# Sample cross attention on VectorE passes or on TensorE column groups

## What was changed

The samples' products move to TensorE. Each product has one block of 32 stationary columns, mostly zero, with one sample's query (or probabilities) in its own column, and keys or values as the 256 moving columns. Its result goes to one of four groups of 32 partitions of PSUM bank 7. The four heads' scores accumulate there, so that one softmax over 128 partitions serves all samples and heads. Two transposes turn the probabilities, one strided copy lays them out, and the values are multiplied in the same way. The host lays keys and values out for this. Six of the eight value loads have buffers that do not wait for the key ring in the old order: three go to the space of x_hi and x_lo. The softmax's normalising multiply of the prompt moves from ACT and POOL to DVE. The masks that POOL made for spreading rows are gone, and two memsets take their place.

```diff
-        def s_scores_dve(i):
-            for n in (2 * i, 2 * i + 1):
...
-                        ins = nc.vector.tensor_tensor_reduce(keys, keys, query, 1.0, 0.0,
-                                                             ALU.mult, ALU.add, att_c[:, 0, at:at + 1])
+        def s_row(n, q):
+            return ps[QUAD * q:QUAD * (q + 1), 7 * BANK:7 * BANK + MEM]
+        def s_out(n, q):
+            return ps[QUAD * q:QUAD * (q + 1), 7 * BANK + MEM:7 * BANK + 2 * MEM]
+        def qm_dve(i):
...
+            tiles = (qx_a if i < 2 else qx_b)[:, 2 * (i % 2):2 * (i % 2) + 2, :]
+            for half in range(2):
+                n = 2 * i + half
+                ins = nc.vector.tensor_copy(qm[:, n, :, :, n], tiles[:, :, 4 * half:4 * half + 4])
+            ins.then_inc(qm_done, 1)
+        def s_scores_pe(i):
+            nc.tensor.wait_ge(qm_done, i + 1)
             for n in (2 * i, 2 * i + 1):
+                nc.tensor.wait_ge(cache_loaded[n % 3], 16 * (n // 3 + 1))
+                for d in range(2):
+                    for q in range(4):
+                        mm = nc.tensor.matmul(s_row(n, q), qm[:, n, d, q, :],
+                                              cache[:, n % 3, (q * 2 + d) * MEM:(q * 2 + d + 1) * MEM],
+                                              start=n == 0 and d == 0, stop=n == 7 and d == 1)
+                mm.then_inc(cache_used, 1)
         def xq_pe():
             def after(j):
-                if j >= 2:
-                    (q_spread_pe if j % 2 else q_rows_pe)(j // 2 - 1)
+                if j >= 3 and j % 2:
+                    s_scores_pe(j // 2 - 1)
...
-        def probs_pool(c):
...
             p = v4(att_p[:, c % 2, :])
-            nc.gpsimd.tensor_tensor(p, p, inv.unsqueeze(2).to_broadcast([P, XH, MEM]), ALU.mult).then_inc(pr_done, 1)
+            nc.vector.tensor_tensor(p, p, inv.unsqueeze(2).to_broadcast([P, XH, MEM]), ALU.mult).then_inc(pr_done, 1)
...
+        def load_v(n):
+            to, landed, _ = v_at(n)
+            if 3 <= n < 6:
+                nc.gpsimd.wait_ge(cache_used, n + 3)
+            if n >= 6:
+                nc.gpsimd.wait_ge(v_used, n - 5)
+            nc.gpsimd.dma_start(to, A["cache"][NS + n]).then_inc(landed, 16)
...
-        def s_values_dve(b):
...
+        def pm_dve():
+            nc.vector.wait_ge(p_turned, 1)
...
+            nc.vector.tensor_copy(out, source).then_inc(pm_done, 1)
+        def s_values_pe(n):
+            values, landed, times = v_at(n)
+            if n == 0:
+                nc.tensor.wait_ge(pm_done, 1)
+            nc.tensor.wait_ge(landed, 16 * times)
+            for m in range(MT):
+                for q in range(4):
+                    mm = nc.tensor.matmul(s_out(n, q), pm_cols(n, m, q),
+                                          values[:, (q * MT + m) * MEM:(q * MT + m + 1) * MEM],
+                                          start=n == 0 and m == 0, stop=n == 7 and m == 1)
+            mm.then_inc(v_used, 1)
         def att_pe():
             score_pe(0)
-            q_rows_pe(XH - 1)
+            s_scores_pe(XH - 1)
             score_pe(1)
-            q_spread_pe(XH - 1)
             score_pe(2)
-            s_softmax_pe()
+            p_turn_pe()
             turn_pe(0)
             score_pe(3)
             turn_pe(1)
-            s_spread_pe(0)
+            s_values_pe(0)
+            s_values_pe(1)
             turn_pe(2)
-            s_spread_pe(1)
+            s_values_pe(2)
+            s_values_pe(3)
             turn_pe(3)
             for n in range(8):
-                if n < 6:
-                    s_spread_pe(n + 2)
                 o_pe(n)
+                if n < 4:
+                    s_values_pe(n + 4)
+                if n == 5:
+                    so_turn_pe()
             nc.tensor.wait_ge(so_lo, 1)
         def att_dve():
             softmax_dve(0)
-            q_rows_dve(XH - 1)
+            s_max_dve()
             probs_dve(0)
+            s_probs_dve()
             softmax_dve(1)
-            s_scores_dve(XH - 1)
             softmax_dve(2)
-            s_max_dve()
+            pm_dve()
             probs_dve(1)
...
-            for b in range(2, NS):
-                s_values_dve(b)
-                o_dve(b - 2)
-            o_dve(NS - 2)
+            for n in range(6):
+                o_dve(n)
             so_dve()
-            o_dve(NS - 1)
+            o_dve(6)
+            o_dve(7)
```

More of the change, by code:

```diff
@@ L62 @@
 RAW = 2
+QUAD = 32
+PM_COLS = 8 * 257
 GAMMA = [float(np.exp(np.log1p(-np.exp2(np.float64(-5.0 - h))))) for h in range(HR)]
@@ L186, in build @@
         h = sb("h", [P, DT, T])
-        x_hi = sb("x_hi", [P, DT, T], F32R)
-        x_lo = sb("x_lo", [P, DT, T], F32R)
+        x_part = ExitStack()
+        x_hi = sb("x_hi", [P, DT, T], F32R, x_part)
+        x_lo = sb("x_lo", [P, DT, T], F32R, x_part)
+        x_part.close()
+        v_part = ExitStack()
+        v_early = sb("v_early", [P, 3, 2048], F32, v_part)
+        pm = sb("pm", [P, PM_COLS], F32, v_part)
+        v_part.close()
+        sb("hold_x", [P, 2 * DT * T], F32)
         w_raw = [sb(f"w_raw{i}", [P, KH * P]) for i in range(RAW)]
@@ L239, in build @@
                                          [("qx_b", [P, 4, T])], [("ob_hi", [P, 4, T])])
[L242 to L246, removed]
+        g_t, ret_lo, qm, att_0 = region("g", HT4, [("g_t", [P, HR, T])],
+                                                   [("ret_lo", [P, HR, T])],
+                                                   [("qm", [P, 8, 2, 4, QUAD])],
+                                                   [("att_0", [P, XH, SEQ])])
         z_t, ssd_lo, att_1 = region("z", HT4, [("z_t", [P, 4, T])], [("ssd_lo", [P, 4, T])],
@@ L270, in build @@
                          [("ret_hi", [P, HR, T])],
-                         [("cache", [P, 3, 2048]), ("s_rows", [NS * XH, MEM]), ("s_stat", [NS * XH, 4])],
+                         [("cache", [P, 3, 2048]), ("s_rows", [P, MEM]), ("s_stat", [P, 4])],
                          [("y_out", [P, DT, T])])
@@ L289, in build @@
         att_s = sb("att_s", [P, 2, 3 * XH], F32, mix)
-        att_c = sb("att_c", [P, 2, 4 * NS * 2], F32, mix)
         def chunk(c):
@@ L325, in build @@
         inv_hi, inv_lo = inv_parts[0:HR, :], inv_parts[LOW:LOW + HR, :]
-        pick_r = flat(x_hi)[0:LOW + NS * XH, 0:NS * XH * P].rearrange("p (r c) -> p r c", r=NS * XH)
-        sr = flat(x_lo)[0:LOW + NS * XH, 0:MEM]
         mix.close()
@@ L1730, in build @@
         picks_made = sem("picks_made")
[L1731 to L1735, removed]
+        qm_done = sem("qm_done")
         smx_done = sem("smx_done")
@@ L1738, in build @@
         spr_done = sem("spr_done")
-        sr_hi_done = sem("sr_hi_done")
-        sr_lo_done = sem("sr_lo_done")
-        ab_done = sem("ab_done")
+        p_turned = sem("p_turned")
+        pm_done = sem("pm_done")
+        v_loaded = [sem(f"v_loaded{i}") for i in range(3)]
+        v_used = sem("v_used")
+        so_rows = sem("so_rows")
+        so_turned = sem("so_turned")
         so_hi = sem("so_hi")
@@ L1744, in build @@
         W_XQ, W_XO = STAGES["xq"], STAGES["xo"]
-        NROW = NS * XH
-        def q_rows_pe(i):
-            for pr in range(2):
[L1753 to L1784, removed]
@@ L1786, in s_scores_dve @@
-        def s_scores_dve(i):
-            for n in (2 * i, 2 * i + 1):
[L1789 to L1795, removed]
-                        ins = nc.vector.tensor_tensor_reduce(keys, keys, query, 1.0, 0.0,
-                                                             ALU.mult, ALU.add, att_c[:, 0, at:at + 1])
-                ins.then_inc(cache_used, 1)
+        def s_row(n, q):
+            return ps[QUAD * q:QUAD * (q + 1), 7 * BANK:7 * BANK + MEM]
@@ new lines, in s_out @@
+        def s_out(n, q):
+            return ps[QUAD * q:QUAD * (q + 1), 7 * BANK + MEM:7 * BANK + 2 * MEM]
+        def qm_dve(i):
+            if i == 0:
+                nc.vector.wait_ge(picks_made, 1)
+            for pr in range(2):
+                nc.vector.wait_ge(pair_free[pr], W_XQ.freed + i + 1)
+            tiles = (qx_a if i < 2 else qx_b)[:, 2 * (i % 2):2 * (i % 2) + 2, :]
[3 more added lines that the diff above has]
+            ins.then_inc(qm_done, 1)
@@ L1810, in xq_act @@
                 ahead(unit_hi, W_XQ, j // RING, j % RING)
-                if j >= 2 and j % 2 == 0:
-                    q_rows_act(j // 2 - 1)
         def xq_dve():
@@ L1819, in xq_dve @@
                 ahead(unit_lo, W_XQ, j // RING, j % RING)
[L1820 to L1831, removed]
+                if j % 2:
+                    qm_dve(j // 2)
         def score_pe(c):
@@ L1876, in probs_dve @@
             nc.vector.reciprocal(inv, total).then_inc(inv_done, 1)
[L1878 to L1884, removed]
-        def probs_pool(c):
-            mx, total, inv = att_stats(c)
-            nc.gpsimd.wait_ge(inv_done, c + 1)
+            nc.vector.wait_ge(inv_done, c + 1)
             p = v4(att_p[:, c % 2, :])
```

(132 more changed lines are left out.)

## What the kernel has to compute

```python
c = rmsnorm(h, p['x_norm'])
qx = (c @ p['w_xq']).reshape(Bsz, L, X_HEADS, X_HEAD_DIM)
s = jnp.einsum('blhd,bmhd->bhlm', qx, mem_k.astype(x.dtype)).astype(f32) * (X_HEAD_DIM ** -0.5)
att = jax.nn.softmax(s, axis=-1).astype(x.dtype)
o = jnp.einsum('bhlm,bmhd->blhd', att, mem_v.astype(x.dtype)).reshape(Bsz, L, X_HEADS * X_HEAD_DIM)
h = h + (o @ p['w_xo']).astype(x.dtype)
h = h + (0.5 * swiglu(rmsnorm(h, p['ffn2_norm']), p['ffn2_w1'], p['ffn2_w3'], p['ffn2_w2'])).astype(x.dtype)
```

## The kernel as it stood

| part of the page | value |
|---|---|
| span of the profiled execution | 1327.2 us |
| PE busy | 1271.5 us (96%) |
| DVE busy | 670.7 us (51%) |
| ACT busy | 428.2 us (32%) |
| POOL busy | 111.3 us (8%) |
| chain that ended last, by engine | PE 89%, DVE 6%, issue 2%, ACT 2% |
| loads of keys and values | 16 of 1024 KB, median 5.1 us to landing |

### One profiled run, no edit

One profiled execution on the slowest core, in us unless ns is written; L12 is line 12 of the kernel. 1 busy time (PEld: TensorE's weight loads), 2 busy tenths in 40 slices (PEclk: granted clock), 3 DMA queues, 4 the chain that ended last, 5 costly groups with the idle time before them and its releaser, 6 DMA issues.

```text
span 1327.2 us, 24068 instructions
## 1 busy us (share of the span) xinstructions
PE 1271.5 (96%) x9921; PEld 1214.2 (91%) x9921; DVE 670.7 (51%) x1079; ACT 428.2 (32%) x572; POOL 111.3 (8%) x104
## 2 busy tenths in 40 slices
PE   6999999999999999999899998899999999999996
PEld 5999999999999989998758997569999999999995
DVE  5444444443325538767886547765444444452222
ACT  5322222222222232456324321423533334331111
POOL 4000000000001000234460012200000000000000
PEclk8999999999999999999999999699999999999997
DMA  4322222332223212222555246432222222232201
GB/s 149 102 89 95 95 90 85 106 120 98 87 69 113 83 59 70 104 64 89 190 188 181 95 178 219 177 108 85 76 95 95 91 85 93 95 131 91 104 22 65
DMA packets 34339, 140.43 MB, mean 106 GB/s; under 512 B 4032, under 2 KB 4224, under 8 KB 31856
## 3 DMA queue, kind: packets, MB, share of 16 engines
q1 hardware_dynamic: 28512, 109.31, 24.5%
q0 software_dynamic: 5776, 30.41, 6.2%
HBM read 130.65 MB, written 9.06 MB: 105 GB/s over the span
## 4 chain that ended last, share of the span: by engine, by line
PE 89%; DVE 6%; issue 2%; ACT 2%; DMA 0%; POOL 0%; DVEq 0%; SPq 0%; ACTq 0%
PE ps L410 28%; PE ps L412 27%; PE ps L411 27%; DVE cache L2002 1%; PE ps L1298 1%; PE ps L502 1%; PE ps L528 1%; DVE x_lo L549 1%; PE ps L1922 1%; DVE q_t L1448 1%; PE ps L1032 1%; PE ps L1846 0%; DVE att_s L1859 0%; ACT w_hi L363 0%; DVE cache L1796 0%
## 5 line engine op out<-in xcount | busy, mean ns | idle before, releaser
L410 PE MATMUL ps<-x_lo,w_hi 128*128 128x260 f32 (+1 forms) x1984 | 571.0, 288 | 18.4 <-DVE x_lo L549 12.4
L412 PE MATMUL ps<-x_hi,w_hi 128*128 128x260 f32 (+1 forms) x1984 | 563.9, 284 | 0.0
L411 PE MATMUL ps<-x_hi,w_lo 128*128 128x260 f32 (+1 forms) x1984 | 562.5, 284 | 0.0
L410 PEld LDWEIGHTS ps<-x_lo,w_hi 128*128 128x128 f32 x1984 | 377.0, 190 | 23.7 <-DVE w_lo L373 11.9
L411 PEld LDWEIGHTS ps<-x_hi,w_lo 128*128 128x128 f32 x1984 | 376.8, 190 | 2.0 <-issue 1.9
L412 PEld LDWEIGHTS ps<-x_hi,w_hi 128*128 128x128 f32 x1984 | 377.1, 190 | 0.0
L373 DVE TENSOR_TENSOR w_lo<-w_raw,w_hi 128x1024 fp32r<-128x1024 f32 (+1 forms) x188 | 248.0, 1319 | 106.8 <-ACT w_hi L363 100.4
L363 ACT ACTIVATE w_hi<-w_raw 128x1024 fp32r<-128x1024 f32 (+1 forms) x184 | 203.1, 1105 | 136.8 <-PE ps L412 118.7
L410 PE MATMUL ps<-gu_lo,w_hi 128*128 128x260 f32 x704 | 198.9, 283 | 0.0
L411 PE MATMUL ps<-gu_hi,w_lo 128*128 128x260 f32 x704 | 198.7, 282 | 0.0
L412 PE MATMUL ps<-gu_hi,w_hi 128*128 128x260 f32 x704 | 198.4, 282 | 0.0
(11 more groups left out here) (316 smaller groups left out, 1407.5 us busy)
## 6 DMA issues: line engine op xcount, KB each, us to landing
w_raw<-in_w_up SPq DMA_DIRECT2D x88, 512.0 KB, 3.4
w_raw<-in_w_down SPq DMA_DIRECT2D x32, 704.0 KB, 4.0
cache<-in_cache POOLq DMA_DIRECT2D x16, 1024.0 KB, 5.1
w_raw<-in_w_qk SPq DMA_DIRECT2D x8, 512.0 KB, 3.4
w_raw<-in_w_xbc SPq DMA_DIRECT2D x8, 512.0 KB, 3.4
w_raw<-in_w_gz SPq DMA_DIRECT2D x8, 512.0 KB, 3.5
w_raw<-in_w_xk SPq DMA_DIRECT2D x8, 512.0 KB, 3.4
w_raw<-in_w_xv SPq DMA_DIRECT2D x8, 512.0 KB, 3.8
```

Source lines behind the costliest of these rows:

```text
L410: nc.tensor.matmul(out, w_h, m_l, start=start, stop=False)
L411: nc.tensor.matmul(out, w_l, m_h, start=False, stop=False)
L412: return nc.tensor.matmul(out, w_h, m_h, start=False, stop=stop)
```

## Forecast, written ahead of the run

VectorE's key and value passes were taken to bound the 65.3 us attention stage. Saving 10 us there, up to 2 us in xo, less 1 or 2 us in the projection, made 11 us: 1318 us, between 1307 and 1329.

## On the chip

Run time went down by 1.4%.

The kernel after takes 1307.3 us (median of 4 runs, 1305.03 to 1307.81) against 1328.8 us for the kernel before on the same chip (4 runs, 1323.91 to 1328.95). The ratio is 0.9856, with a 95% interval of 0.9836 to 0.9876. The profiled execution spans 1305.7 us, 21.5 us less than the one before. The ratio is not the quotient of the two medians: all 29 executions of the kernel before took 1323.3 to 1329.7 us, the longer ones with the lower mean granted clock (0.974 to 0.977 against 0.977 to 0.980). By the ratio the gain is 19 us, by the medians 21.5. In what follows a gain that stands beside a ratio is worked out from the ratio, and differences of one or two microseconds between single traces are no more than indications.

A forecast was written before the change was run, and what follows sets the result against it.

The forecast's parts named there:

- Overlap of the column groups: Samples' products on TensorE: four column groups work at once, so 256 instructions take 14 us instead of 56.
- the forecast's way to the other side: Projection and attention: four float32 streams do not overlap, products take 21 and 35 us, about 1355 us; slower given 0.12.
- the term of the attention's end: Attention stage: outputs from about 847 us and an end near 870 us, saving 10 us.
- the softmax chain in front: Attention before the outputs: four score chunks of 3.6 us, softmax and turns in between, outputs from about 847 us.
- the projection: Query projection: takes 5 us of added products, sheds 4 us of row spreading, and loses 1 or 2 us.
- xo: Product after the attention: starts at a clock of 0.63; a busier TensorE should give back up to 2 us.
- the wait for the last key load: Projection's end: the last key load waits for a buffer freed there, so TensorE may wait a little.

The follow-up runs named there:

- the second product put back: Kernel after, with two unneeded GpSimd mask products of 64 x 2048 elements added after the first three value loads; 1308.5 us, ratio 0.9864 to the kernel before.

## Afterwards

### Why the time fell, and by more than forecast

**Direction and cause: right.** The forecast said that VectorE and not TensorE sets the attention stage, and that taking the samples' multiply-and-sum passes off VectorE shortens it. The main cause of the measured gain, 21.5 us of 1328.8 by the medians and 19 us by the ratio, is VectorE work that the change removes: the samples' passes and one instruction that GpSimd held up. With VectorE's 96 passes of the stage cut to an eighth of their columns and GpSimd's large mask made small, and everything else as in the kernel before, the time fell to 0.9867 (0.9838 to 0.9896) of it; the whole change gives 0.9856 (0.9836 to 0.9876). Each cut alone gave less: the small mask 0.9955 (6 us), the short passes 0.9945 (7 us).

**A cost that the forecast missed.** The forecast put all of it down to the passes, of which it counted 28 us in the stage, nearly all on the chain of waits. In fact 96 passes lay there, 32.8 us, and only 18.8 us of the stage's 65.3 in the chain are passes, of 36 us on VectorE as a whole. Beside them one VectorE instruction on four columns took 5.97 us instead of 0.17, because GpSimd was making a mask of 64 x 4096 elements in the same time (823.05 to 830.07; the instruction ended at 830.11). With a mask of a thirty-second of that size it took 0.17 us. The chain before showed this line as 6 us of VectorE time, and the forecast neither named it nor asked why it took so long. Its sum was not off for that, because it laid out the stage after the change directly and took that from 65.3 us; its account of what the stage before consisted of was incomplete. The change removes that mask, because no row has to be spread any more.

**Overlap of the column groups: right, and necessary.** The forecast read from another stage of the kernel that products on two halves of the array start every 55 ns instead of 110, and took a quarter of the full price for four groups, 55 ns an instruction. Measured were 60 ns (32 instructions in 1.9 us). With seven eighths of the products sent to one group the same 32 took 7.02 us, 219 ns each, and the time was 1342.6 us, 1.3% above the kernel before: the forecast's way to the other side, which it had put at 1355 us, is real though smaller, and only the four groups keep the change from it. The Trainium skill, "TensorE: Matmul & The Clock Gate", section "Part 3: Packing small matmuls — row/col tiling", gives 2.38 times for three column groups with 512 moving columns. The trace agrees in kind and shows 219/60 = 3.6 times for four groups with 256.

**Size: the term of the attention's end was mis-sized.** The forecast laid the lists out by hand and had the outputs begin at 847 us and the stage end near 870, a saving of 10 us; the outputs began at 843.2 and the stage ended at 862.2, a saving of 19.1 us in the stage's length. Four microseconds of the difference are the softmax chain in front, which ran tighter than laid out. Another four are the outputs, 19.0 us instead of 23. Here a slip of addition of 6 us stands against costs set 2 us too low: eight output tiles of 1.7 us and four value sets of 0.9 us, the forecast's own terms, make 17 us and not 23; measured were 1.7 to 2.0 us a tile and 1.0 us a set. The last microsecond is rounding (815.5 to 870 is a saving of 10.8) and the later start. The other terms held: the projection lost 0.6 us (forecast 1 to 2), xo gained 1.9 us between the two traces (up to 2), the wait for the last key load was 0.4 us. The gain of 11 us that the forecast added up is about half of what came. That the time, 1307.3 us, still lies in the range of 1307 to 1329, by 0.3 us, is owed to the width of the range and not to the sum.

**The clock: part of the picture, its share not shown.** Before, the granted clock averaged 0.77 up to the outputs and 0.83 behind; after, it was 1.00, with TensorE busy for 44.9 of 46.2 us. With matmuls of no use filling the longest idle time of the kernel before, 8.60 us, the clock stayed at 1.00 there and the next score chunk ended 4 us sooner, yet the time stayed the same (1.0005, 0.9991 to 1.0018). The next softmax began only 2 us sooner, because VectorE's passes ended at 839.6, and these 2 us went as TensorE, after its wait for VectorE, ran on at a granted clock of 0.55. So the low clock costs where TensorE is the last to arrive, and keeping it up needs the waits for VectorE to go, which is what the change does. How much of the gain is the clock's is not shown. In the kernel with short passes alone the chunk stands in the chain with 5.11 us; with the small mask as well it takes 3.66.

**What stays open.** Whether the two cuts help each other or only add up: 6 and 7 us alone make 13, both together gave 18, and the intervals do not separate it. Nor is the equal ratio of the two cuts and the whole change a proof that nothing else matters: the intervals are 0.3% wide on either side, 4 us, the stage took 49.0 us with the two cuts and 46.2 after the change, and with the cuts the first output tile still ran at half clock (3.56 us). The move of the prompt's normalising multiply from ScalarE and GpSimd to VectorE and the earlier value loads were not tried alone; the kernel with both cuts kept the old multiply and the old loads and gained as much, so little can hang on them, unless its smaller sample work on TensorE hides it (a spread for one sample takes 0.67 us there, a value set 1.0 us in the kernel after). What GpSimd's multiply costs in the stage before can be read from two lines, one of GpSimd and one of VectorE:

```profile
843.58 1.89 POOL L1890 TENSOR_TENSOR att_p<-att_p,att_s 128x1024 f32<-128x1024 f32 x1 [2.98 <-DVE att_s L1876]
```

```profile
844.22 1.39 DVE L1970 TENSOR_SCALAR s_rows<-s_rows,s_stat 32x256 f32<-32x256 f32 x1
```

The scaling of the samples' probabilities ends at 845.61, just behind the multiply (845.47); a scaling of as many columns takes 0.35 us in the kernel after, where the multiply is gone from GpSimd. This is a second hold-up of the same kind, of about 1 us, and it was not removed in any run of the kernel before.

### To carry to other kernels

When an engine is on the chain, look at the duration of each of its instructions there against its like elsewhere: a tiny instruction of 6 us can be a hold-up by a neighbour, here GpSimd, and then a removable cost by itself (6 us here). Small products with at most 32 stationary columns can move to TensorE at about a quarter of their price if consecutive ones go to different groups of output partitions; without that the same move was a loss here (1.3%). Before filling TensorE's idle time to keep its clock up, ask who arrives last and whether the next wait brings the low clock back: filling one idle time of 8.60 us changed nothing here.

### What the runs showed of the hardware

- VectorE and GpSimd: a VectorE scaling of 4 or 256 columns in SBUF that began during a GpSimd product was held until about its end: 5.97 us instead of 0.17 (product to 830.07, end 830.11), 4.66 (product to 823.75, end 823.79), 1.39 instead of 0.35 (product to 845.47, end 845.61), and a multiply of two SBUF operands that began in one waited for its end too, 2.52 instead of 1.23 (product to 827.5, end 828.57). Not held were a scaling of a single column (0.15 us at 824.68, beside the second product put back) and reciprocals of one and of four columns (0.15 us at 844.04, 0.18 us at 825.84). A scaling was held by a memset too, 0.83 instead of 0.35 (memset to 829.36, end 829.51), but the multiply ran its last microsecond beside that memset (from 827.54). A pass with one operand in SBUF and one in PSUM took its usual 0.42 us beside a product (848.15 to 850.04). A reduction that read PSUM and began at 822.89, just before the 7.02 us product, took its usual 1.22 us beside it. The Trainium skill, "SBUF — State Buffer", section "Who interferes with whom", states that VectorE shares a pair of ports with GpSimd: a mode that a scaling can enter and that takes both ports shuts GpSimd out or is shut out for a whole instruction, an operation with two SBUF inputs contends with GpSimd only where GpSimd reads SBUF, and a reduction never contends on this chip. The traces fit this, the multiply beside the memset, whose row has no input, included; none shows which mode the scalings were in.
- Four column groups with four different moving operands from SBUF work side by side at 60 ns an instruction of 256 float32 columns, against 219 ns in one group (32 instructions in 1.93 and in 7.02 us). The weight loads of 32 columns, 110 ns each, did not show in the chain.
- The granted clock fell to 0.50 also behind an idle time of 2.80 us (the chunk behind it took 5.93 us in the chain, instead of 3.67) and to 0.55 behind one of 2.16 us, and it stayed at 1.00 through one of 0.49 us.
